# Second layer's latents: merges of three branches for both tiles at once, the last branch tile by tile

## The edit

In stage 3 alone, the 24 merges of the first three branches are made for tiles 1 and 2 together, 256 columns wide instead of 128, in the gaps where tile 1's merges stood. The eight merges of the last branch (the scan's) stay tile by tile. Tile 2's segments L shrink from 32 to 8 and come before or between tile 1's head and queries; the output of tile 2 follows directly on tile 1's queries, and the norm of tile 2's scan moves ahead of tile 1's norm. The plan counts a joint merge as two. `together(s)` is None for a joint merge, and `ts` are both tiles. The same replacement of `ts[0]` by `together(s)` is made where ScalarE and VectorE call `merge`.

```diff
--- before.py
+++ after.py
@@ -137,6 +137,14 @@
 NORM_MERGES = FIRST_MERGES[len(FIRST_MERGES) - 3:]
 
 
+
+JOINT = [False, False, False, True]
+
+
+def together(s):
+    return None if JOINT[s] else tiles(s)[0]
+
+
 def c_fill(s):
 
 
@@ -155,8 +163,10 @@
 def later_merges(s, t):
 
 
+    if t == 2 and not JOINT[s]:
+        return list(enumerate(MERGES))
     if t == 2:
-        return list(enumerate(MERGES))
+        return list(enumerate(MERGES))[len(FIRST_MERGES):]
     return [(i, MERGES[i]) for i in range(len(FIRST_MERGES), len(MERGES))] if s % 2 == 0 else []
 
 
@@ -258,11 +268,11 @@
     if kind == "mid":
         return 0.9 * nt, 3.9 * nt, 0.8 * nt, 0.0, 5.5 * nt
     if kind == "C":
-        n = sum(job[0] == "gb" for job in attention_jobs(seg))
+        n = sum(1 + (job[4] is None) for job in attention_jobs(seg) if job[0] == "gb")
         own = (0.9, 4.4, 1.4) if seg[3] == 0 else (3.0, 4.6, 1.4)
         return (*(a + n * b for a, b in zip(own, MERGE_NEEDS)), n * MERGE_NEEDS[3], max(11.0, own[0] + 2.7 * n))
     if kind == "N":
-        n = len(attention_jobs(seg))
+        n = sum(1 + (job[4] is None) for job in attention_jobs(seg))
         return (*(a + n * b for a, b in zip((0.0, 5.9, 0.0, 0.0), MERGE_NEEDS)), 7.0 + 0.5 * n)
     if kind == "Y":
         return 0.5, 0.0, 0.6, 0.0, 1.5
@@ -324,6 +334,14 @@
     c += [("out", s, hf, ts[0]) for hf in range(2)]
     if s % 2 == 0:
         return c + [("norm", s, 0, k) for k in range(2)] + [("head", s, 0)] + [("q", s, 0, i) for i in range(4)]
+
+    if JOINT[s]:
+        some = [("L", s, 2, i) for i, _ in later_merges(s, 2)]
+        c += [("N", s, 2), ("norm", s, 1, 0), ("Y", s, 2), ("norm", s, 1, 1)] + some[:2]
+        c += [("head", s, 1)] + some[2:4] + [("q", s, 1, 0)] + some[4:]
+        c += [("q", s, 1, i) for i in range(1, 4)]
+        c += [("out", s, hf, 2) for hf in range(2)]
+        return c + [("norm", s, 2, k) for k in range(2)] + [("head", s, 2)] + [("q", s, 2, i) for i in range(4)]
 
 
     def later(a, b):
@@ -551,7 +569,7 @@
     if kind == "C":
         u, half = seg[2], seg[3]
         t, _ = c_units(s)[u]
-        some = [merge(n, j, ts[0]) for n, j in c_fill(s)[2 * u + half]]
+        some = [merge(n, j, together(s)) for n, j in c_fill(s)[2 * u + half]]
         some += [merge(LAST_N, j, ts[0]) for j in last_fill(s, u, half)]
         if half == 0:
             return [("rb", s, u)] + some
...
@@ -1057,17 +1075,20 @@
                 def merge(n, j, t):
 
 
+                    some = ts if t is None else (t,)
                     if j == 0:
-                        wait_emptied(pe, "yT", s, n, t)
-                    cols = slice(local(t) * P, (local(t) + 1) * P)
+                        for t1 in some:
+                            wait_emptied(pe, "yT", s, n, t1)
+                    cols = slice(local(some[0]) * P, (local(some[-1]) + 1) * P)
+                    w = cols.stop - cols.start
                     wb = block(pe, "wb", s, n, j // 4, t).rearrange("p (c n) -> p c n", c=4)
                     wg = block(pe, "wg", s, n, j // 2, t).rearrange("p (c n) -> p c n", c=KC)
                     out = begin("gb", s, n, j, t)
                     for k in range(KC):
-                        pe.matmul(out[:, 0:P], wg[:, k, (j % 2) * P:(j % 2 + 1) * P], o.hT[:, k, cols],
+                        pe.matmul(out[:, 0:w], wg[:, k, (j % 2) * P:(j % 2 + 1) * P], o.hT[:, k, cols],
                                   start=k == 0, stop=k == KC - 1)
                     for k in range(4):
-                        last = pe.matmul(out[:, T:T + P], wb[:, k, (j % 4) * P:(j % 4 + 1) * P], o.yT[n][:, k, cols],
+                        last = pe.matmul(out[:, T:T + w], wb[:, k, (j % 4) * P:(j % 4 + 1) * P], o.yT[n][:, k, cols],
                                          start=k == 0, stop=k == 3)
                     done(last, "gb", s, n, j, t)
 
@@ -1251,7 +1272,7 @@
                     out = begin("rb", s, u)
                     done(pe.matmul(out, ones, diag.rearrange("p h s -> p (h s)"), start=True, stop=True), "rb", s, u)
                     for n, j in some[2 * u]:
-                        merge(n, j, ts[0])
+                        merge(n, j, together(s))
                     for j in last_fill(s, u, 0):
                         merge(LAST_N, j, ts[0])
                     yield "C", s, u, 1
...
@@ -1293,7 +1314,7 @@
                     yield "N", s, t
                     if t == ts[0]:
                         for n, j in NORM_MERGES:
-                            merge(n, j, t)
+                            merge(n, j, together(s))
                     yield "Y", s, t
                     pe.wait_ge(sem("yc_ready"), n_of(l, t) + 1)
                     y_transposed(LAST_N, (t,))
@@ -1533,7 +1554,8 @@
                     if at >= 2:
 
                         act.wait_ge(sem("sg_used"), at - 1)
-                    act.activation(o.sg[:, at % 2, 0:P], src[:, 0:P], ACT.Sigmoid).then_inc(sem("sg_ready"), 1)
+                    w = T if t is None else P
+                    act.activation(o.sg[:, at % 2, 0:w], src[:, 0:w], ACT.Sigmoid).then_inc(sem("sg_ready"), 1)
 
                 some = EARLY_MODS.get(s, [])
 
...
@@ -2008,14 +2030,15 @@
                 def merge(n, j, t):
 
                     at = merge_at(s, n, j, t)
-                    cols = slice(local(t) * P, (local(t) + 1) * P)
-                    src = wait_filled(v, "gb", s, n, j, t)[:, T:T + P]
+                    cols = slice(0, T) if t is None else slice(local(t) * P, (local(t) + 1) * P)
+                    w = cols.stop - cols.start
+                    src = wait_filled(v, "gb", s, n, j, t)[:, T:T + w]
                     v.wait_ge(sem("sg_ready"), at + 1)
-                    dst = o.merged[:, j, cols] if n == MERGE_ORDER[0] else o.prod[:, 0:P]
-                    empties(v, v.tensor_tensor(dst, src, o.sg[:, at % 2, 0:P], ALU.mult), "gb", s, n, j, t)
+                    dst = o.merged[:, j, cols] if n == MERGE_ORDER[0] else o.prod[:, 0:w]
+                    empties(v, v.tensor_tensor(dst, src, o.sg[:, at % 2, 0:w], ALU.mult), "gb", s, n, j, t)
                     v.sem_inc(sem("sg_used"), 1)
                     if n != MERGE_ORDER[0]:
-                        step(v.tensor_tensor(o.merged[:, j, cols], o.merged[:, j, cols], o.prod[:, 0:P], ALU.add))
+                        step(v.tensor_tensor(o.merged[:, j, cols], o.merged[:, j, cols], o.prod[:, 0:w], ALU.add))
 
                 if s in EARLY_MODS:
                     yield "m", s, 0
...
```

More of the change, by code:

```diff
@@ L564, in attention_jobs @@
     if kind == "N":
-        return [merge(n, j, ts[0]) for n, j in NORM_MERGES] if seg[2] == ts[0] else []
+        return [merge(n, j, together(s)) for n, j in NORM_MERGES] if seg[2] == ts[0] else []
     if kind == "Y":
```

## What the kernel has to compute

```python
def trunk_layer(x, mod, lp, layer_idx, ctx):
    h = x * (1.0 + sc1) + sh1
    # one projection of h: inputs of the branches A, B, C, D, and `gates`, 4 x 1024 columns
    ...
    y = merge_branches((ya, yb, yc, yd), gates, lp['w_branch'], lp['w_out'])
    x = layer_norm(ALPHA * x + g1 * y, lp['ln_g'][0], lp['ln_b'][0])
    h2 = x * (1.0 + sc2) + sh2
    f = peer_ffn(h2, lp['peer_wq'], lp['peer_keys'], lp['peer_u'], lp['peer_v'])
    x = layer_norm(ALPHA * x + g2 * f, lp['ln_g'][1], lp['ln_b'][1])

def merge_branches(ys, gates, w_branch, w_out):
    g = jax.nn.sigmoid(gates.reshape(B, T, N_BRANCH, D_MODEL))
    proj = jnp.einsum('btne,ned->btnd', jnp.stack(ys, axis=2), w_branch)   # 512 -> 1024 per branch
    return jnp.sum(g * proj, axis=2) @ w_out

def peer_ffn(h, wq, keys, u, v):      # 8 heads x 16 picks = 128 experts per token
    q = (x @ wq)...; experts, gate = top 16 of 16 x 16 sums of the best keys, softmax
    a = gelu(einsum('nkd,nd->nk', u[experts], x))
    return einsum('nk,nkd->nd', gate * a, v[experts])
```

## Baseline

| what | before |
|---|---|
| median of three runs | 3470.45 us (3465.44 to 3479.95) |
| profiled execution: its own time, its span | 3462.22 us, 3460.4 us |
| TensorE, busy | 2580.2 us (75%) |
| VectorE, busy | 1872.2 us (54%) |
| GpSimd, busy (it issues the gathers) | 1694.3 us (49%) |
| ScalarE, busy | 477.9 us (14%) |
| read from HBM | 1181.18 MB, 342 GB/s over the span |
| chain that ended last | PE 36%, POOL 25%, DVE 17%, issue 11%, DMA 6% |
| mean granted TensorE clock | 0.836 |

### Profiler output for the unedited kernel

How to read it: one execution, slowest core, us unless ns; L and a number is a source line. 1 busy time by engine, 2 the same in 40 slices (tenths; PEclk the granted TensorE clock), 3 DMA queues, 4 the chain that set the end, 5 groups by cost and what they waited for, 6 DMA issues and landing times.

```text
span 3460.4 us, 40259 instructions
## 1 busy us (share of the span) xinstructions
PE 2580.2 (75%) x14508; PEld 1617.9 (47%) x14508; DVE 1872.2 (54%) x4856; ACT 477.9 (14%) x1270; POOL 1694.3 (49%) x1540
## 2 busy tenths in 40 slices
PE   8998898699986868785636789869998614666276
PEld 6797666477755758360000157648666510000011
DVE  1333878743286575734478057864338588545601
ACT  2412123221100121010000002222110000000000
POOL 0000357522435453437776656752334477776764
PEclk8999898899987989896558999989998757655699
DMA  9776999789988997989999978978998899999997
GB/s 356 273 254 243 370 392 399 281 307 360 388 323 337 409 385 294 358 338 362 375 337 358 371 293 333 384 275 310 371 389 328 336 375 368 363 372 356 353 372 282
DMA packets 280562, 1187.84 MB, mean 343 GB/s; under 512 B 33145, under 2 KB 36249, under 8 KB 235309
## 3 DMA queue, kind: packets, MB, share of 16 engines
q0 software_dynamic: 221184, 805.40, 61.9%
q1 hardware_dynamic: 51576, 369.79, 27.3%
q10 hardware_dynamic: 7604, 10.08, 0.8%
HBM read 1181.18 MB, written 3.94 MB: 342 GB/s over the span
## 4 chain that ended last, share of the span: by engine, by line
PE 36%; POOL 25%; DVE 17%; issue 11%; DMA 6%; another core or an unknown queue 2%; ACT 2%; ACTq 0%; SPq 0%; DVEq 0%; POOLq 0%
POOL rows L2443 25%; PE bank L1044 8%; PE bank L1067 8%; DVE rows L2375 5%; PE bank L1340 4%; DMA rows<-in_peer_u,picked 4%; PE bank L1070 4%; PE bank L1314 3%; PE bank L1382 2%; DMA rows<-in_peer_v,picked 1%; PE bank L991 1%; PE bank L1033 1%; PE bank L1001 1%; PE bank L1347 1%
## 5 line engine op out<-in xcount | busy, mean ns | idle before, releaser
L2443 POOL DMA_INDIRECT rows<-in_peer_u,picked x768 | 931.6, 1213 | 1018.0 <-DVE picked L2375 422.5
L2375 DVE CUSTOM_DVE_ANT_0 rows<-rows,h 128x1024 f32<-128x1024 f32 x768 | 920.3, 1224 | 417.9 <-DMA rows<-in_peer_u,picked 387.0
L2443 POOL DMA_INDIRECT rows<-in_peer_v,picked x768 | 762.6, 993 | 723.0 <-PE bank L1382 421.0
L1382 PE MATMUL bank<-rows,spread 128*32 128x512 f32 x3072 | 792.4, 707 | 297.1 <-DMA rows<-in_peer_v,picked 241.0
L1382 PEld LDWEIGHTS bank<-rows,spread 128*32 128x32 f32 x3072 | 107.9, 116 | 896.0 <-DMA rows<-in_peer_v,picked 667.3
L1044 PE MATMUL bank<-ring,hT 128*128 128x256 f32 x1920 | 469.1, 404 | 11.1 <-ACT hT L1478 8.9
L1044 PEld LDWEIGHTS bank<-ring,hT 128*128 128x128 f32 x1920 | 386.1, 205 | 73.9 <-ACT hT L1478 10.0
L1067 PE MATMUL bank<-hT,ring 128*128 128x128 f32 x2944 | 380.8, 284 | 21.2 <-issue 20.5
L1067 PEld LDWEIGHTS bank<-hT,ring 128*128 128x128 f32 x2944 | 358.2, 198 | 80.5 <-issue 79.4
L2015 DVE TENSOR_TENSOR arena<-bank,arena 128x128 f32<-128x128 f32 x192 | 55.9, 291 | 332.6 <-ACT arena L1536 309.9
L1442 ACT COPY arena<-bank 128x256 f32<-128x256 f32 (+3 forms) x314 | 122.3, 389 | 534.5 <-PE bank L1044 218.4
(11 more groups left out here) (252 smaller groups left out, 2283.7 us busy)
## 6 DMA issues: line engine op xcount, KB each, us to landing
ring<-in_blocks SPq DMA_DIRECT2D x326, 1024.0 KB
rows<-in_blocks SPq DMA_DIRECT2D x22, 1024.0 KB, 7.7
rows<-in_peer_u,picked POOLq DMA_INDIRECT x768
rows<-in_peer_v,picked POOLq DMA_INDIRECT x768
arena<-in_keys ACTq DMA_DIRECT2D x4, 1024.0 KB
out<-x SPq DMA_DIRECT2D x3, 512.0 KB, 6.7
states<-in_states ACTq DMA_DIRECT2D x2, 520.0 KB, 7.3
x<-in_x_sample SPq DMA_DIRECT2D x1, 1024.0 KB, 20.7
```

The costliest lines, as they stand in the source:

```text
L1382: last = pe.matmul(bank[EXPERT_BANKS[hf]][at:at + 32, :], spread_w[:, w0:w0 + 32], r[:, hf * 512:(hf + 1) * 512], start=c == 0, stop=c == 31)
L2375: row_used(v.tensor_tensor_reduce(out=r, in0=r, in1=h2[:, local(t), :], scale=1.0, scalar=0.0, op0=ALU.mult, op1=ALU.add, accum_out=act2[: ...
L2443: g.indirect_dma_start(row[m % ROWS], None, flat[kind], bass.IndirectOffsetOnAxis(ap=at, axis=0))\
```

## Measured

The edit cost 1.2% of the run time.

The changed kernel took 3512.84 us, the median of 10 runs (3503.36 to 3522.41), beside 3473.04 us for the kernel before (10 runs). The ratio is 1.0117, with a 95% interval of 1.010 to 1.0134: it is slower by about 40 us, where 3446 us were forecast.

A forecast was written before the change was run, and what follows sets the result against it. Stage 3's scan was taken as bound by TensorE, and the kernel by gathers from tile 1's first expert gather on. With `u` starting about where it did and about 24 us regained behind it: 3446 us, range 3418 to 3474.

The forecast's parts named there:

- TensorE's work hardly changes, 60 us of it enter the scan: Stage 3's scan: 24 x 2.5 = 60 us of matmuls enter, delaying tile 1's queries; 64 us leave the stretch after them.
- lighter DMA: Before tile 1's `u` gathers: perhaps 15 us given back against queries that come 60 us later.
- 18.9 MB fewer transfers, worth 47 to 52 us at most: Tile 2's own load of 18 blocks removed; its transfer time at 361 to 400 GB/s is the gain's upper bound.
- The first tile's `u` gathers start about where they did: After tile 1's queries: 100 us to the first `u` gather, half of it picking, were to absorb the later queries.
- about half of 100: Between tile 1's queries and first `u` gather: estimated share of picking in these 100 us; `u` needs only its first half.
- A cleaner `u` phase gives back about 24 us: Stretch behind the `u` start, 2700 to 2750: 19 missing gathers, 29 us at 1.5 us each, most of it regained.
- The way to the other side: Fuller scan holds back tile 1's picks and stage 2's `v` rows; `u` 50 us later, 24 back: about 3496 us.
- 14 in 100 for slower: Whole kernel: chance of slower by over 0.5%, beside 0.64 for faster by over 0.5% and 0.22 for within 0.5%.

## Review

### Why the prediction was wrong

The main cause of the measured loss is TensorE work put ahead of the first tile's expert queries, in a stretch where TensorE was already busy for 48.65 of 50 us. With the joint merges made only 128 columns wide on TensorE, and the change otherwise as it was, 60 us of matmuls left that stretch and the kernel got 55 us faster, by the ratios to the kernel before: 0.996 (0.9947 to 0.9973), where the change had 1.0117 (1.010 to 1.0134). The end of those queries went back from 2628 to 2572 us, and the last `v` gather of the stage before from 2727 to 2672. With the second tile's merges only moved forward, nothing joint and no transfer saved, the kernel took 3543.58 us beside 3484.48; this agrees in kind, but there more `v` sums also came ahead of the queries, which ended 97 us later than before.

Point by point:

- **TensorE's work hardly changes, 60 us of it enter the scan.** Right. A joint merge took 5.18 us against 5.36 for two. But of the 60 us perhaps 15 were to come back by lighter DMA, and none did: the first tile's queries ended 65 us later (2628 against 2563), in a scan where TensorE was still busy for 49.33 of 50 us. The Trainium skill, page "TensorE: Matmul & The Clock Gate", section "Back-to-back issue gap", has the isolated gap between matmuls grow with the columns streamed, N / 2.4 + 2.5 ns when warm. The trace agrees in kind: a group of 16 instructions took 3.45 us at 256 columns and 1.79 at 128, 1.93 times as much.
- **18.9 MB fewer transfers, worth 47 to 52 us at most.** The bytes were right (1181.18 to 1162.30 MB). But they were saved in the scan, which waited for TensorE and not for them. DMA's share fell there from 0.91 to 0.50 between 2400 and 2450 us, and only about half of that was the shared blocks: the rest were `v` gathers that went out later, 18 instead of 40 in the 150 us from 2350. With the same blocks shared and the joint merges 128 columns wide, the share was 0.87. Over the stretch from 2325 us to the end of the first tile's `u` gathers, DMA was free for 132 us instead of 56.
- **The first tile's `u` gathers start about where they did.** This is the step that failed, and it failed twice. First, the start before was misread: the chain of waits has a gather at 2663 us, but GpSimd's timeline shows the first `u` gather at 2619, and the one at 2663 is the ninth, which waited for the first dot product. So not 100 us but 56 lay between the queries and that gather. The picks were sized well at about half of 100: in two kernels whose first `u` gather waited for its indices alone (with every joint merge a segment of its own, and with the second tile's merges only moved forward), it went out 51 and 52 us after the queries. That leaves some 5 us of slack (an estimate) and not 50. Second, the `v` gathers of the stage before, which stand ahead in the same queue, were named but given no delay. In the changed kernel only 18 of them went out in the 150 us from 2350, and the last at 2727 instead of 2618, because their sums stood in TensorE's order between matmuls that now came later. The `u` gathers started at 2729, 110 us later. Even the ninth one, which was taken for the first, came 89 us later, at 2752.
- **A cleaner `u` phase gives back about 24 us.** Right in kind and too small: the phase went from 262 to 199 us, 63 us back. The sum is 110 - 63 = 47 us, and the rest up to the last gather takes 558 us instead of 553. Together that is the 51 us between the profiled executions; the medians lie 40 us apart.
- **The way to the other side.** It was named: a fuller scan holds back both picks and `v` rows, `u` starts 50 us later, 3496 us. The mechanism is the one that came, with other sizes: the start was 110 us later and not 50, and 63 us came back and not 24. That the sum, 3496 us, was still 17 us below the measured time is two misses that partly cancel. And 14 in 100 for slower was low for a step that rested on an estimated slack.

What the order behind the queries adds was tested too. With the last `v` sums of the stage before put ahead of the second tile's output projection, the kernel had a ratio of 1.0072 (1.0047 to 1.0097), so about 16 of the 40 us came back by that order alone. With every joint merge as a segment of its own, so that `v` sums could stand between them, DMA's share in the scan rose to 0.84 and the last `v` gather went out at 2598, but the queries ended 46 us later still, GpSimd then waited 125.66 us for the indices, and the ratio was 1.015. And in the kernel before, with only four `v` rows' sums put behind the second tile's queries, 107.11 us of waiting cost 1.5%: an order alone can cost as much as the change did. In the kernel with the joint merges 128 columns wide, the order of the change stayed and the first `u` gather still went out 55 us later than before, but the `u` phase took 196 us instead of 262. So of the 110 us by which that start came late, about half are the added matmuls and half the order, and in that kernel the shorter phase gave the order's half back. The 55 and the 16 us don't add up to the 40, as each change of the one shifts the other. That the saved transfers gave anything back is not settled: the merges moved alone have a ratio of 1.0171 (1.0124 to 1.0219), and the change 1.0117 (1.010 to 1.0134), but the intervals overlap, and the two orders are not the same.

### What to carry to other kernels

Before work is moved forward, look at the engine that it lands on, and at which consumer stands behind it: in a stretch where TensorE is busy for 97%, 60 us put ahead of the matmuls that release the next phase were 55 us on the end, and the 18.9 MB saved beside them didn't make up for it. Read the start of a phase from the timeline of the engine that issues it, not from the chain, which shows only the pieces that were last. When a queue is served in a fixed order, list what stands ahead in it as well as what its own inputs need; with the sums of four rows put late in the kernel before, four of the 128 gathers behind them went out and the other 124 waited for 107.11 us.

### What the hardware showed that was not expected

The same group of 16 matmuls took about twice as long just after TensorE had waited. TensorE's timeline of the kernel before (start us, us, engine, line, operation, in brackets the idle time before):

```profile
2616.07 1.05 PE L1382 MATMUL bank<-rows,spread 128*32 128x512 f32 x4 [0.96 <-DMA rows<-in_peer_v,picked]
2619.75 1.92 PE L1382 MATMUL bank<-rows,spread 128*32 128x512 f32 x4 [2.63 <-DMA rows<-in_peer_v,picked]
2621.60 3.78 PE L1067 MATMUL bank<-hT,ring 128*128 128x128 f32 x16
...
2628.14 2.05 PE L1067 MATMUL bank<-hT,ring 128*128 128x128 f32 x16
```

Behind waits of 0.96 and 2.63 us the group took 3.78 us, and the next one of its kind 2.05. The granted clock was 1.00 from 2612 to 2616 us, 0.50 from 2619.0 to 2625.4 and 1.00 again from 2625.4 to 2628: this is the lower of its two levels, 1.2 GHz and not 2.4, for some 6 us. In the scan, where TensorE was busy for 48.65 of 50 us, it stood at 1.00. The Trainium skill, page "TensorE: Matmul & The Clock Gate", section "What's actually happening", says that the throttled state is the default and that activity releases it; these rows agree. In the `u` phases, where TensorE was idle, the clock stood at 0.50 (2750 to 2800 us after the change).
